# First layer's experts: pairs in two 64-column strips with shared weight slabs, in place of one expert at a time over 128 columns

## The diff under test

The first layer's experts are worked on in pairs (0 and 1, 2 and 3, and so on). One of a pair takes columns 0 to 63 of the array and rows 0 to 63 of the output, the other the upper 64. Each pair makes as many passes as its fuller expert has groups of 64 tokens, and at least one. Its six slabs are held during these passes. The next pair's gate slabs are loaded when the last pass has read gate, likewise up, and down. There is one set of buffers for gathered rows, hidden values and outputs. The store moves to the ScalarE queue, the list of passes is worked out on VectorE, four slabs of the next layer are asked for at the end instead of one, and the rows of the scratch tensor zeroed beforehand go from 8 blocks of 128 to 16, zeroed after the modulation products. The second layer's own scheme stays.

```diff
-MSLOT = (4, 5, 1, 2, 3, 0)
-
-
-CAP = (P, P // 2)
-NEAR = ((4, 5), (3, 0), (1, 2))
+
+CAP = P // 2
+MAXPASS = NT * P // CAP
+NPAIRS = NE // 2
+
+SLABS = (((4, 5), (2, 3), (0, 1)), ((4, 5), (3, 0), (1, 2)))
...
-                pairs = sp.value_load(ni[0:1, ITEMS:ITEMS + 1], min_val=NE // 2, max_val=ITEMS // 2)
-                with sp.Fori(1, pairs) as q:
-                    for u in range(2):
-                        e = sp.value_load(ni[0:1, bass.ds(2 * q + u, 1)], min_val=0, max_val=NE - 1)
-                        for kind, slot, w in load_item(u, bass.ds(e, 1)):
-
-                            if kind < 2:
-                                sp.wait_ge(m["gu"], 4 * q + (2 * u - 4 + kind + 1))
-                            else:
-                                sp.wait_ge(m["y"], 4 * q + (2 * u - 4 + 2))
-                            load_expert(sp, l, slot, kind, w)
-                        store_item(sp, l, m, u, 2 * q + (u - 2))
-                store_item(sp, l, m, 0, 2 * pairs - 2)
-                if l + 1 < DEPTH:
-                    load_slab(l + 1, 0)
-                store_item(sp, l, m, 1, 2 * pairs - 1)
+                for p in range(1, NPAIRS):
+                    done = sp.value_load(ni[0:1, p:p + 1], min_val=1, max_val=2 * ITEMS)
+                    for kind, (sig, v) in enumerate(((m["gu"], done), (m["gu"], done + 1), (m["y"], done + 1))):
+                        sp.wait_ge(sig, v)
+                        for u in range(2):
+                            load_expert(sp, l, SLABS[l][kind][u], kind, weights[kind][2 * p + u:2 * p + u + 1])
+                done = sp.value_load(ni[0:1, NPAIRS:NPAIRS + 1], min_val=1, max_val=2 * ITEMS)
+                for n in range(4):
+                    if n % 2 == 0:
+                        sp.wait_ge(m["gu" if n == 0 else "y"], done + 1)
+                    load_slab(l + 1, n)
...
+                G, UP, HT_ = ps[2], ps[3], (ps[6], ps[1])
+                X, Y = (ps[4], ps[5]), (ps[7], ps[0])
+
+                def gather_T(u, hf):
+
+                    pe.wait_ge(m["xg"], 16 * u + 16)
+                    for c in range(4):
+                        mm = pe.transpose(X[hf][:, c * P:(c + 1) * P], xg[:, (4 * hf + c) * P:(4 * hf + c + 1) * P], ident)
+                    mm.then_inc(m["xt"], 1)
...
+                def strips(out, lhs, slots, cols, n):
+                    for k in range(n):
+                        for v in range(2):
+                            mm = pe.matmul(out[v * CAP:(v + 1) * CAP, :], lhs[:, k, v * CAP:(v + 1) * CAP], cols(slab[slots[v]], k),
+                                           start=k == 0, stop=k == n - 1)
+                    return mm
+
+                for hf in range(2):
+                    gather_T(0, hf)
                 pe.wait_ge(s["ni"], 1)
+                count = pe.value_load(ni[0:1, ITEMS:ITEMS + 1], min_val=NPAIRS, max_val=ITEMS)
+                with pe.Fori(0, count) as u:
+                    loaded = pe.value_load(passes[0:1, bass.ds(u, 1)], min_val=16, max_val=16 * NPAIRS)
+                    pe.wait_ge(m["xtA"], u + 1)
+                    pe.wait_ge(m["xtD"], u + 1)
+                    for kind, B in enumerate((G, UP)):
+                        for v in range(2):
+                            pe.wait_ge(m_in[l][SLABS[l][kind][v]], loaded)
+                        strips(B, xgT[:, 0], SLABS[l][kind], lambda sl, k: sl[:, k, :], KC).then_inc(m["gu"], 1)
+                    gather_T(u + 1, 0)
+                    pe.wait_ge(m["h"], u + 1)
                     for k in range(4):
+                        mm = pe.transpose(HT_[k // 2][:, k % 2 * P:(k % 2 + 1) * P], hh[:, k * P:(k + 1) * P], ident)
                     mm.then_inc(m["ht"], 1)
+                    gather_T(u + 1, 1)
+                    pe.wait_ge(m["htA"], u + 1)
+                    pe.wait_ge(m["htD"], u + 1)
+                    for v in range(2):
+                        pe.wait_ge(m_in[l][SLABS[l][2][v]], loaded)
+                    for hf, free in enumerate(("yA", "yD")):
+                        pe.wait_ge(m[free], u + 1)
+                        strips(Y[hf], hhT, SLABS[l][2], lambda sl, k: sl[:].rearrange("p (k j) n -> p k (j n)", k=4)[:, k, hf * HALF:(hf + 1) * HALF],
+                               4).then_inc(m["y"], 1)
...
+                with act.Fori(0, count) as u:
+                    act.wait_ge(m["gu"], 2 * u + 1)
+                    act.activation(sg[:], ps[2][:], ACT.Silu).then_inc(m["sig"], 1)
+                    tokens(u + 1)
+                    act.wait_ge(m["ht"], u + 1)
+                    act.activation(hhT[:, 0:2], HT_[:, 0:2 * P].rearrange("p (c n) -> p c n", c=2), ACT.Copy).then_inc(m["htA"], 1)
+                    act.wait_ge(m["y"], 2 * u + 1)
+                    act.wait_ge(m["yo"], 16 * u + 16)
+                    act.activation(yg[:, 0:HALF], Y0[:], ACT.Copy).then_inc(m["yA"], 1)
+                    act.wait_ge(m["yA"], u + 2)
+                    act.wait_ge(m["yD"], u + 2)
+                    act.dma_start(y_d[bass.ds(u * P, P), :], yg[:]).then_inc(m["yo"], 16)
...
+                    big = r(4)
+                    small_ = r()
+                    edge, most, first, count = small_[:, 0:8], small_[:, 8:16], small_[:, 16:24], small_[:, 24:25]
+                    b3 = big[:, 0:NE * MAXPASS].rearrange("p (e f) -> p e f", f=MAXPASS)
+                    step(TS(edge, rcst[:, R_IT:R_IT + MAXPASS], cap, None, ALU.mult))
+                    step(TT(b3, cnt[:, 0:NE].unsqueeze(2).to_broadcast([P, NE, MAXPASS]), edge.unsqueeze(1).to_broadcast([P, NE, MAXPASS]), ALU.is_gt))
+                    step(RED(over, b3, AX, ALU.add))
+                    both = over.rearrange("p (e u) -> p e u", u=2)
+                    step(TT(most.unsqueeze(2), both[:, :, 0:1], both[:, :, 1:2], ALU.max))
+                    step(TS(most, most, 1.0, None, ALU.max))
...
+                    with dve.Fori(0, rounds) as u:
+                        dve.wait_ge(m["gu"], 2 * u + 2)
+                        dve.wait_ge(m["sig"], u + 1)
+                        TT(hh[:], ps[3][:], sg[:], ALU.mult).then_inc(m["h"], 1)
+                        dve.wait_ge(m["ht"], u + 1)
+                        dve.tensor_copy(hhT[:, 2:4], ps[1][:, 0:2 * P].rearrange("p (c n) -> p c n", c=2)).then_inc(m["htD"], 1)
+                        tokens(u + 1)
+                        dve.wait_ge(m["y"], 2 * u + 2)
+                        dve.wait_ge(m["yo"], 16 * u + 16)
+                        dve.tensor_copy(yg[:, HALF:D], Y1[:]).then_inc(m["yD"], 1)
...
+                    pool.memset(normg[:], 0.0).then_inc(s_zset, 1)
+                    pool.wait_ge(s_zset, 2)
+                    rows = y_d[NPAIRS * P:ITEMS * P, :].rearrange("(i p) d -> p i d", p=P)
+                    pool.dma_start(rows, normg[:].unsqueeze(1).to_broadcast([P, ITEMS - NPAIRS, D])).then_inc(s_zero, 16)
...
+                def gather(col, taken):
+                    pool.tensor_copy(cur[:, 0, 0:1], lst[:, col]).then_inc(m["cur"], 1)
+                    pool.wait_ge(m["cur"], taken)
+                    pool.sem_inc(m["cur"], 1)
+                    pool.indirect_dma_start(xg[:], None, h2_d, bass.IndirectOffsetOnAxis(ap=cur[:, 0, 0:1], axis=0)).then_inc(m["xg"], 16)
+
+                gather(slice(0, 1), 1)
+                pool.wait_ge(s["h2"], T)
+                rows1(l + 1)
+
+                with pool.Fori(1, count + 1) as i:
+                    pool.wait_ge(m["xt"], 2 * i)
+                    gather(bass.ds(i, 1), 2 * i + 1)
```

More of the change, by code:

```diff
@@ L160, in backbone @@
         tmp3 = sb("tmp3", o, [1536])
+        passes = sb("passes", o, [ITEMS], I32)
         biasq = sb("biasq", o, [2, QUAD])
@@ L200, in backbone @@
         e = m0 + 4 * W_CQKV
-        xg = sb("xg", e, [2, D]); e += 2048
-        yg = sb("yg", e, [2, D]); e += 2048
+        xg = sb("xg", e, [D]); e += 2048
+        yg = sb("yg", e, [D]); e += 2048
+        xg1 = sb("xg1", e - 3072, [D])
+        yg1 = sb("yg1", e - 1024, [D])
         pick = sb("pick", e - 4096, [LT, P])
@@ L223, in backbone @@
         yg2 = sb("yg2", 16384 + 4096 + 8 * PADW, [2, D])
-        chosen = [(xg[:, t % 2, :], yg[:, t % 2, :]) if t < 2 else (xg2[:, t % 2, :], yg2[:, t % 2, :]) for t in range(NT)]
+        chosen = [(xg[:], yg[:]), (xg1[:], yg1[:]), (xg2[:, 0, :], yg2[:, 0, :]), (xg2[:, 1, :], yg2[:, 1, :])]
         ropt = sb("ropt", m0 + 4 * W_CQKV + 1024 + 2048 + 2048 + 256, [4, 256])
@@ L250, in backbone @@
         near = {n: sem(f"near_{n}") for n in ("pick", "xt", "xA", "xD", "gu", "sig", "h", "ht", "htA", "comb", "ct", "ctA", "y", "yA", "yD", "sum", "out", "parts", "shares", "part")}
-        mnames = ["gu", "sig", "h", "xt", "xtA", "xtD", "ht", "htA", "y", "yA", "yD", "cur"]
+        mnames = ["gu", "sig", "h", "xt", "xtA", "xtD", "ht", "htA", "htD", "y", "yA", "yD", "cur", "xg", "yo"]
         M = [{n: sem(f"moe_{n}") for n in mnames}, near]
         m_in = [[sem(f"moe_in{l}_{i}") for i in range(6)] for l in range(DEPTH)]
```

(220 more changed lines are left out.)

87 lines of the change are left out of this document (12 added, 75 removed).

## What the kernel has to compute

```python
def moe(h, l, P):
    t = h.reshape(-1, d)
    s = jax.nn.sigmoid((t @ P['router_w']).astype(jnp.float32))
    sel = s + P['router_bias'].astype(jnp.float32)
    gscore = lax.top_k(sel.reshape(-1, N_GROUPS, EXPERTS_PER_GROUP), TOP_K)[0].sum(-1)
    gbest = jnp.argmax(gscore, axis=-1)
    in_group = (jnp.arange(N_EXPERTS) // EXPERTS_PER_GROUP)[None, :] == gbest[:, None]
    _, idx = lax.top_k(jnp.where(in_group, sel, -jnp.inf), TOP_K)
    w = jnp.take_along_axis(s, idx, axis=-1)
    w = w / jnp.sum(w, axis=-1, keepdims=True)
    ...
    for e in range(N_EXPERTS):
        he = jax.nn.silu(t @ wg[e]) * (t @ wu[e])
        out = out + combine[:, e:e + 1] * (he @ wd[e])
```

## Baseline

| what | value |
|---|---|
| median time (3 runs, 1863.56 to 1865.11) | 1863.76 us |
| profiled execution, its own time | 1863.16 us |
| its span | 1861.3 us |
| TensorE busy | 1650.6 us, 89% of the span |
| gate and up of the first layer's items, L877, 128x512 | 512 instructions, 32 per item |
| first gate matmul of the first layer's experts starts | 790.91 us |
| last copy of their output (L1762) starts | 1154.86 us |
| its last store and the first gather back, on the chain | 2.65 and 5.23 us |

### Its profile

How to read it: one execution, slowest core, us unless ns; L and a number is a source line. 1 busy time by engine, 2 the same in 40 slices (tenths; PEclk the granted TensorE clock), 3 DMA queues, 4 the chain that set the end, 5 groups by cost and what they waited for, 6 DMA issues and landing times.

```text
span 1861.3 us, 17323 instructions
## 1 busy us (share of the span) xinstructions
PE 1650.6 (89%) x6317; PEld 862.2 (46%) x6317; DVE 620.3 (33%) x1486; ACT 365.9 (20%) x777; POOL 206.9 (11%) x256
## 2 busy tenths in 40 slices
PE   2599879799999999299999997798899998699897
PEld 0246434466744445244444443364467544434342
DVE  0219967355511114300000001686624212411111
ACT  1114122234500012001111111233324202000000
POOL 3008101231000001200000001154000000000000
PEclk9799989899999999599999999799758998799999
DMA  9222203998003074168998895632300048299996
GB/s 341 102 91 74 90 18 111 326 355 324 22 20 135 0 264 148 36 205 325 327 326 326 326 325 196 227 119 96 130 0 1 29 159 327 92 393 395 393 396 248
DMA packets 155682, 363.92 MB, mean 196 GB/s; under 512 B 7216, under 2 KB 11696, under 8 KB 155616
## 3 DMA queue, kind: packets, MB, share of 16 engines
q1 hardware_dynamic: 141936, 327.08, 48.2%
q0 software_dynamic: 11952, 30.70, 4.7%
q10 hardware_dynamic: 1728, 5.26, 0.7%
HBM read 347.17 MB, written 15.84 MB: 195 GB/s over the span
## 4 chain that ended last, share of the span: by engine, by line
PE 77%; DVE 12%; DMA 4%; issue 3%; POOL 2%; ACT 1%; SPq 0%; POOLq 0%; ACTq 0%; DVEq 0%
PE bank L586 37%; PE bank L877 12%; PE bank L788 9%; PE bank L894 6%; PE bank L580 5%; DVE cv L1418 5%; PE bank L567 2%; PE bank L781 2%; DMA slab<-in_w_mod 2%; POOL cv L1856 2%; PE bank L798 1%; DVE tmp L1463 1%; PE bank L739 1%; PE bank L857 1%; DMA biasq<-in_b_mod 1%
## 5 line engine op out<-in xcount | busy, mean ns | idle before, releaser
L586 PE MATMUL bank<-slab,hT 128*128 128x512 f32 (+2 forms) x1312 | 539.4, 570 | 4.6 <-ACT hT L929 3.1
L586 PEld LDWEIGHTS bank<-slab,hT 128*128 128x128 f32 x1312 | 251.0, 192 | 279.7 <-issue 270.1
L877 PE MATMUL bank<-slab,xgT 128*128 128x512 f32 x512 | 225.1, 598 | 8.6 <-DVE xgT L1752 5.0
L877 PEld LDWEIGHTS bank<-slab,xgT 128*128 128x128 f32 x512 | 96.6, 191 | 127.8 <-issue 123.6
L788 PE MATMUL bank<-slab,xgT 128*64 128x512 f32 x512 | 116.0, 608 | 16.9 <-issue 16.9
L586 PE MATMUL bank<-headT 64*128 64x512 f32 (+3 forms) x192 | 107.2, 646 | 20.2 <-ACT prob L1094 10.9
L1418 DVE SCALAR_TENSOR_TENSOR cv<-ypad,convc,cv 128x512 f32<-128x512 f32 (+1 forms) x180 | 124.1, 763 | 0.0
L894 PE MATMUL bank<-slab,hhT 128*128 128x512 f32 x256 | 112.6, 593 | 0.7 <-ACT hhT L1195 0.7
L1580 DVE TENSOR_TENSOR tmp<-bank,sgt 128x512 f32<-128x512 f32 x24 | 16.6, 692 | 220.8 <-ACT sgt L1117 220.8
L1757 DVE TENSOR_TENSOR hh<-bank,sg 128x512 f32<-128x512 f32 x16 | 11.1, 692 | 230.7 <-PE bank L877 230.7
L788 PEld LDWEIGHTS bank<-slab,xgT 128*64 128x64 f32 x512 | 40.7, 140 | 90.3 <-issue 90.3
(11 more groups left out here) (308 smaller groups left out, 1697.2 us busy)
## 6 DMA issues: line engine op xcount, KB each, us to landing
slab<-in_moe_w_gate SPq DMA_DIRECT2D x32, 2048.0 KB, 15.6
slab<-in_moe_w_up SPq DMA_DIRECT2D x32, 2048.0 KB, 19.4
slab<-in_moe_w_down SPq DMA_DIRECT2D x32, 2048.0 KB, 11.1
slab<-in_w_mod SPq DMA_DIRECT2D x24, 2048.0 KB, 13.2
slab<-in_w_in SPq DMA_DIRECT2D x18, 2048.0 KB, 7.8
slab<-in_w_out SPq DMA_DIRECT2D x4, 2048.0 KB, 9.7
y_d<-yg SPq DMA_DIRECT2D x16, 512.0 KB, 9.1
rowA<-mod_d POOLq DMA_DIRECT2D x8, 512.0 KB, 8.7
```

Source lines behind the costliest of these rows:

```text
L586: mm = pe.matmul(pb(key)[0:rows, c:c + n], lhs[k], rhs[k], start=k == 0, stop=k == len(lhs) - 1)
L877: mm = pe.matmul(B[:], xgT[:, u, k, :], slab[slot][:, k, :], start=k == 0, stop=k == KC - 1)
```

## A guess before measuring

TensorE was taken to bound the first layer's experts before, weight loads the one-pass pairs after. The stage at 348.5 us saves 15 us, the end costs 3: -12 us, so 1852 us, range 1828 to 1874.

## Timing with the edit

Run time went down by 2.9%.

The changed kernel takes 1810.21 us (median of 4 runs, 1809.95 to 1813.82) against 1864.43 us for the kernel before, measured beside it. The ratio is 0.9711, with a 95% interval of 0.9694 to 0.9728, so 54 us less. That is outside the forecast range of 1828 to 1874, on the fast side.

The account below looks back on a forecast made before the run.

Parts of the forecast that it names:

- Cost of a pass: First layer's expert stage: a pass costs TensorE what an item does; with transposes and a tighter chain, 23.1 us.
- Number of passes: First layer's experts: with 64 tokens on average and uneven routing, five pairs of eight at two passes as likeliest.
- the forecast's own price of 15 us: First layer's expert stage: each further pair that needs two passes adds 15 us.
- The rival that it named: First layer's routing even enough for seven or eight two-pass pairs; seven give about 1882 us; slower had 0.30.
- A one-pass pair bound by its loads: First layer's experts: each pair still loads 12.6 MB; with a store and a gather, about 34.5 us.
- A two-pass pair: First layer's experts: 46.2 us, plus some 3.5 us for late loads and down slabs, 49.7 us.
- 46.2 + 3.5: Two-pass pair, first layer: 46.2 us for its passes, some 3.5 us as loads start late and down slabs land late.
- A saved pass is not wholly time saved: First layer's expert stage: each pair must still load 12.6 MB, so a one-pass pair takes about 34.5 us.
- The end: End of the expert stage: store and gather back compete with the next layer's slabs, priced at 3 us.
- The stage prices: First layer's expert stage: 46.2 us for a two-pass first pair, then 49.7 per two-pass and 34.5 per one-pass pair.

## Looking back

### Why the prediction missed

The forecast was 1852 us, 12 us faster, with 1828 to 1874 as its range; the kernel became 54 us faster, 1810.21 us. The main cause of the gain is that the first layer's expert stage makes 11 passes, each over up to 64 tokens of both experts of a pair, where it had 16 items of one expert and up to 128 tokens: it shrank from 364.0 to 319.6 us, 44.4 us less. Two things show it. With at least two passes forced on every pair, so 16 passes, the same scheme took 1910.91 us, slower than the kernel before, which took 1863.88 us when it was measured again beside this run. And a pass costs TensorE 22.9 us where an item cost 22.8, so strips give nothing by themselves.

- **Cost of a pass, taken as 23.1 us: right.** It measured 22.9 us where nothing was waited for. The Trainium skill, TensorEngine Tiling (Array Packing), under Key Properties, says that tiles operate independently and can run matmuls in parallel. The trace agrees: 32 instructions over 64 columns took 7.09 us, 64 of them 13.93, and 32 over all 128 columns took 13.97.
- **Number of passes, taken as five pairs of two passes, the first pair among them: the step that failed.** Three pairs needed two, and the first pair needed one. The profile before held no count of tokens per expert, so five was a guess from an average of 64. The runs show passes and not tokens, so how the routing came to three stays open. At 53 us against 34.4 us a pair, two pairs are worth some 37 us. The range was too narrow for this: at the forecast's own price of 15 us for each such pair, three give about 1822 us, below its lower bound of 1828. The rival that it named, seven or eight such pairs, erred the same way further.
- **A one-pass pair bound by its loads, taken as 34.5 us: right.** The pairs behind the first measured 33.9 to 34.4 us, with 397 GB/s moved.
- **A two-pass pair, taken as 49.7 us: undersized.** It measured 52.3 to 53.1 us. The up slabs can be asked for only once the last pass has read them, and TensorE waited 3.7 to 4.7 us for slabs inside such a pair, where the forecast had 3.5. The granted clock was 0.94 to 0.97 over such a pair: behind its waits gate or up took 8.7 to 8.8 us where it takes 7.1 at full clock. In the 46.2 + 3.5 there was no term for the clock.
- **A saved pass is not wholly time saved: right.** Five passes fewer are 5 x 22.8 = 114 us on paper, and the stage lost 44. With half the weight bytes for all pairs but the first, and so with part of the products on other weights, the stage took 254.6 us, 11 passes at 22.9 and a slow start, and the kernel 1744.28 us. So 65 us of the stage were the bytes of the weights and the lower clock behind the waits for them. By the timeline some 45 of them lie in the four one-pass pairs behind the first, and some 20 in the three two-pass pairs.
- **The earlier start of the stage: missed altogether.** The stage starts 12.9 us earlier, and the forecast had no term for the moved zeroing. The kernel before issued 4 MB of zeros on GpSimd's queue right ahead of 2 KB bias rows, which landed after 15 us; TensorE stood for 9.4 us. With this move alone the kernel before took 1853.2 us instead of 1863.88, 10.7 us less, and the wait was 1.4 us. By the Trainium skill, DMA: Bandwidth & Descriptors, under Two DMAs through the same engine are not ordered, descriptors within one queue of one DMA engine start in order. The trace agrees: the bias rows landed in a median of 13.3 us between 300 and 350 us with the zeros ahead, and in 3.3 us with the zeros alone moved. Busy DMA engines are not enough to explain it, as they moved 388 GB/s between 330 and 340 us with the zeros ahead and 385 GB/s with them moved. Behind the wait of 9.4 us TensorE ran at half the full clock for about 10 us. That the wait caused this is not shown: with the zeroing alone moved, behind a wait of 1.4 us, the clock was 0.58 between 330 and 340 us too, while the changed kernel had 1.00 behind the same wait.
- **The end, priced at 3 us more: right.** It took 4.1 us more, since the last store needed 6.70 us instead of 2.65 beside the next layer's slabs. With three of these four slabs asked for later, the store took 2.63 us and the kernel 1807.13 us, 3.1 us less than the changed kernel.

The stage prices, put to three two-pass pairs and a one-pass first pair, give 23.1 + 3 x 49.7 + 4 x 34.5 = 310 us against 319.6 measured and 348.5 forecast. So the count made the forecast 38 us too slow, the stage prices made it 9 us too fast, the start that it did not have was worth 13 us, and the end took 1 us of that back. With the right count the forecast would have come to 1814 us, 4 us from the measured time. That closeness would have been luck, as the 9 and the 13 us have nothing to do with each other and nearly cancel.

### What to carry to other kernels

Where the amount of work depends on the data, get the count first: each pair moved from two passes to one was worth 19 us here, more than any detail of the pass. Fewer passes pay only down to the time of the loads, so give the price of the saved unit as the difference to that floor and not as the unit's own time. Read a diff for every transfer that it moves, also those far from its subject: a large one ahead of small urgent ones on the same queue cost 10.7 us here.

### What was not expected of the hardware

Waits of 3 to 5 us for a slab often cost more than their own length. Behind most of them the next 32 instructions took 8.6 to 10.0 us, against 7.1 at full clock; in the changed kernel their granted clock was 0.71 to 0.81. Not every wait did this: behind a wait of 3.35 us for gate they took 8.78 us, and behind one of 3.20 us for up 7.09 us at a clock of 1.00. No run here shows what decides between the two. Over a stretch with two-pass pairs the granted clock was 0.95. Between 836 and 1030 us it was 0.94 with these waits, and 1.00 in the run that loads half the bytes and has none of them.
